# Two adaLN chunks move from TensorE at the norm between two layers to VectorE in the stages before

## The chip, the cores and the metric

The kernel runs on the 8 cores of one Trainium2 chip. Each core has a matrix engine (TensorE, PE in the profile), a vector engine (VectorE, DVE), an activation engine (ScalarE, ACT), GpSimd (POOL) and a queue engine for transfers (SyncE, SP). The metric is the device time of the slowest core in microseconds (us). The cores don't talk to one another: seven of them each compute 74 rows of a prompt, the eighth the 32 rows of a sample with its cached keys.

## What is computed

Two layers of a streaming encoder, each with an RMS norm whose shift, scale and residual gate come from a conditioning vector (adaLN), then a final norm:

```python
cond = jax.nn.silu(c)
for i in range(DEPTH):                                   # DEPTH = 2
    mod = (cond @ w_ada[i] + b_ada[i])[:, None, :]       # 2048 -> 3 * 2048
    shift, scale, gate = jnp.split(mod, 3, axis=-1)
    h = _rmsnorm(x, g_norm[i]) * (1 + scale) + shift
    if i % 2 == 0:
        y, rows = _attn_mixer(h, ...)    # 8 differential heads, 8 latent heads, SiLU gate, output projection
    else:
        y, st = _pool_mixer(h, ...)      # trailing means, a linear map per group, SiLU gate, output projection
    x = x + gate * y
return _rmsnorm(x, g_final), ...
```

All data is float32. The product of `cond` with `w_ada` is one row times a large matrix: 2 layers of 2048 x 6144.

## The kernel before, in words

**Weight stream.** All weights of both layers are cut into 439 units of 128 x 1024 float32 (512 KB). SyncE fetches them in the order of use into a ring of 13 places (line 691); a place is fetched into again when its last user has reported (line 690). For the precise products TensorE needs a unit as a high and a low half: ScalarE writes the high half (line 1021, four places), VectorE the low half (line 1194), and TensorE makes three products. The planner lets these two run ahead of the step at hand by 4 units of the stream (`LEAD`, lines 462 to 477). The look-ahead also stops where the high half's place is still in use. At the step `norm1` and the three before it the look-ahead is held at the value of the step before them (lines 476 and 477).

**Steps.** `build_schedule` writes one list of steps; every engine goes through it in this order and does its share of each step. So the order of the list is the order of each engine's queue.

**adaLN chunks.** The product with `w_ada` is cut into 24 chunks of 512 columns, 8 units each. A chunk of kind `ada` is multiplied by TensorE straight from the raw units, four narrow products side by side in its rows and columns (lines 789 to 797); ScalarE copies the result (line 1028) and TensorE adds the parts and turns them (`expand`, step `modT`, line 864). A chunk of kind `vada` is summed by VectorE: for each unit two instructions of 128 x 512, each times one number per partition (lines 1198 to 1213), and then TensorE adds over the partitions with a column of ones (line 858, "spread" below). VectorE writes the result into `mod` (line 1223). The eight chunks of layer 0's shift and scale and the first of layer 1's shift go by TensorE at the start. Of the 15 that remain (`late[1:]`: layer 1's shift and scale, both gates) 13 are `vada` and two, the last two of layer 1's gate, are `ada` steps at `norm1`.

**Where the sums run.** The list `by_vector` holds 9 items for each `vada` chunk: 8 units, and after the fifth the `expand` of the chunk before. In the projections of layer 0 the share `VADA_EARLY` = 0.55 of it is spread over the 28 heavy units (keys, values, latents; lines 263 to 284), behind each of them. A heavy unit keeps TensorE for 24 matmuls of 512 columns; the light units (queries, gates) between them for 6 of them. The rest is spread over 51 places in the attention stage, three to each iteration of a software pipeline over 16 softmaxes (`fill`, lines 348 to 354): one after the exponential is asked for, one after the turning of the weights, one after the values.

**Around the norm.** After attention come the `out` units (output projection of layer 0), the sums and squares, the step `norm1` (line 407; ScalarE writes the normed rows at line 1154), the two `ada` chunks, and the steps `h1T` (turned, scaled and shifted, lines 1429 and 1431; high half line 1157) and `h1_low` (line 1437), which make the input of layer 1. Then, group by group, the units `u`, `pg`, `grp`, and at the end `pout`.

Of the kernel before, what the change touches and what calls it, by code (L numbers as in the profile page):

```python
# [64 lines left out]
FIRST = 1  # L65
# [46 lines left out]
def build_schedule():  # L112
# [5 lines left out]
    def add(kind, **kw):  # L118
        s = Step(kind, last_unit=n.unit - 1, **kw)
        s.done = n.done  # L120
        steps.append(s)
        return s
# [53 lines left out]
    def lane(kind, bank, **kw):  # L176
        s = add(kind, lane=bank, use=n.lane[bank], **kw)
        n.lane[bank] += 1
        return s

    def row(kind, **kw):
        s = add(kind, **kw)
        s.bank, s.row_turn = next_row(kind)
        return s

    def chunk_units(kind, chunk):
        return [lambda p=p: unit(kind, chunk, p) for p in range(PARTS[kind])]

    def expand(a):

        made = [u for u in steps if u.kind in ("ada", "vada") and u.chunk == a and u.last][0]
        nth = made.nth
        if n.attention:
            s = row("modT", chunk=a, nth=nth)
            s.use = n.by_row
            n.by_row += 1
        else:
            s = lane("modT", 7, chunk=a, nth=nth)
            s.bank = 7
        s.what = made.kind  # L200
        found.expand[made.kind, nth] = s
        return s
# [6 lines left out]
    late = [*SHIFT1, *SCALE1, *GATE0, *GATE1]  # L209
    chunks = [chunk_units("ada", a) for a in late[:FIRST]]  # L210
    by_vector = []
    for n_a, a in enumerate(late[FIRST:-2]):
        items = chunk_units("vada", a)
        items[5:5] = [lambda n_a=n_a: expand(late[n_a + FIRST - 1])]
        by_vector += items
# [163 lines left out]
    def gate_rows_of(a, p, at):  # L379

        if p == at:
            found.turn["gateb", a] = lane("gateb", 7, chunk=a)

    def sums_of(kind, j, p, at=0):

        if j and p == at:
            add("sum", what=kind, chunk=j - 1)
        elif j and p == at + 2:
            add("square_x", what=kind, chunk=j - 1)
# [7 lines left out]
    unit("uv", HEADS // 2 - 1)  # L397
    for j in range(4):
        if j == 1:
            expand(late[-3])  # L400
        first = 0 if j == 3 else 4
        for p in range(first, 8):
            unit("out", j, p)
            gate_rows_of(GATE0[j], p, first)
            sums_of("out", j, p, first)
    last_sums_of("out")
    add("norm1")
    for go in chunk_units("ada", late[-2]):
        go()
    lane("h1T", 7, j=0)  # L410
    lane("h1T", 4, j=1)
    expand(late[-2])
    add("h1_low", j=0)
    for go in chunk_units("ada", late[-1]):
        go()

    between = {0: [lambda: add("h1_low", j=1)], 1: [lambda: lane("h1T", 7, j=2)], 2: [lambda: add("h1_low", j=2)],
               3: [lambda: lane("h1T", 4, j=3)], 4: [lambda: add("h1_low", j=3)]}
# [1 line left out]
    for g in range(4):  # L420
        for p in range(8):
            unit("u", g, p)
            if g == 0:
                for go in between.get(p, []):
                    go()
                if p == 2:
                    expand(late[-1])
            if p == 2:
                while grp:
                    grp.pop(0)()  # L430
            gate_rows_of(GATE1[g], p, 4)
        for p in range(8):
            unit("pg", g, p)
            if p == 2:
                lane("pool", 4, g=g)
        for go in chunk_units("grp", g):
            go()
        grp.append(lambda g=g: lane("yT", 7, g=g))
# [10 lines left out]


PLAN = build_schedule()
STEPS = PLAN.steps
UNITS = PLAN.units
# [1181 lines left out]
```

## Time and profile before

| | us |
|---|---|
| median of 3 runs without a profile | 926.01 |
| lowest and highest of them | 925.96, 927.77 |
| the profiled execution | 918.68 |
| span of its slowest core, first to last instruction | 917.1 |
| spans of the 8 cores | 906.0 to 917.1 |

The stages of the slowest core, in us from the start of its span: norm and first products of layer 0 until about 198, projections until 480, attention until 674, the rest of `out` until 719, the norm between the layers until 741, layer 1 until 906, final norm until 917.

The profile has a page with sums, and views of the trace: windows of time, waits by engine, instructions in order of time, and the chain of waits that ended last. A duration is that of one instruction on its engine. In brackets behind a row stands the engine's idle time just before the instruction and what ended it.

### The profile page before, as it was taken

The page shows a single profiled execution, that of the slowest core. Times are in us where ns is not written, and L with a number is a line of the kernel's source. Part 1 is how long each engine was busy: PE and PEld are TensorE (multiplying, and loading weights), DVE is VectorE, ACT ScalarE, POOL GpSimd, SP SyncE. Part 2 cuts the span into 40 slices and gives each one's busy share as a digit, 9 for nine tenths or more (in the row PEclk, how much of TensorE's full clock was granted, in tenths as well). Part 3 has the DMA queues.
Part 4 walks back from the last instruction along what each step waited for, and adds up shares of the span by engine and source line. Part 5 has one row for each costly group of instructions (what it writes and reads, how often), then busy time and mean ns, then how long its engine had stood idle before and what let it go on. Part 6 is the DMA issues. An engine that isn't in the chain of part 4 may idle for free.

```text
span 917.1 us, 12902 instructions; the slowest of 8 cores (906.0 to 917.1 us)
## 1 busy us (share of the span) xinstructions
PE 767.6 (84%) x4026; PEld 554.2 (60%) x4026; DVE 593.5 (65%) x873; ACT 355.6 (39%) x497; POOL 24.1 (3%) x49
## 2 busy tenths in 40 slices
PE   0568889799899869999986598977999869999995
PEld 0126557577677647766854387666787546777663
DVE  3252342556787686696856755767788457888886
ACT  3121211333334424334212223223336447777773
POOL 2000000200000000000001000000000000000000
PEclk9968998899999979989998667988999879999998
DMA  8999999999999757977967455544679999999992
GB/s 223 320 337 325 328 311 307 297 290 265 315 335 296 267 180 230 329 238 260 302 227 239 140 194 200 178 130 143 219 252 336 323 341 333 330 336 331 334 347 110
DMA packets 68051, 247.62 MB, mean 270 GB/s; under 512 B 8504, under 2 KB 8580, under 8 KB 67032
## 3 DMA queue, kind: packets, MB, share of 16 engines
q1 hardware_dynamic: 64752, 235.12, 77.7%
q0 software_dynamic: 3232, 11.68, 4.7%
q8 instruction: 34, 0.56, 0.2%
q14 instruction: 33, 0.27, 0.1%
HBM read 244.93 MB, written 1.84 MB: 269 GB/s over the span
## 4 chain that ended last, share of the span: by engine, by line
PE 59%; DVE 14%; DMA 11%; issue 7%; ACT 5%; SPq 2%; DVEq 1%; ACTq 0%
PE banks L762 58%; DMA w_raw<-in_weights 11%; DVE vada L1210 5%; DVE w_lo L1194 3%; ACT w_hi L1021 2%; SPq L691 1%; PE banks L774 1%; ACT pd L1106 1%; DVE xT L1263 1%; DVE pd L1377 1%; DVE st L1344 0%; ACT h_hi L1081 0%; DVE st L1341 0%; ACT banks L1056 0%; DVE ckv_p L1287 0%
## 5 line engine op out<-in xcount | busy, mean ns | idle before, releaser
L1194 DVE TENSOR_TENSOR w_lo<-w_raw,w_hi 128x1024 fp32r<-128x1024 f32 x233 | 278.4, 1222 | 100.4 <-ACT w_hi L1021 96.7
L1021 ACT ACTIVATE w_hi<-w_raw 128x1024 fp32r<-128x1024 f32 x233 | 240.7, 1055 | 172.5 <-PE banks L762 85.9
L1210 DVE SCALAR_TENSOR_TENSOR vada<-w_raw,cond,vada 128x512 f32<-128x512 f32 x195 | 146.2, 749 | 15.1 <-issue 0.8
L762 PE MATMUL banks<-h_hi,w_hi 128*128 128x512 f32 (+1 forms) x336 | 137.3, 409 | 14.2 <-DVE w_lo L1194 14.2
L762 PE MATMUL banks<-h_hi,w_lo 128*128 128x512 f32 (+1 forms) x336 | 134.3, 400 | 0.0
L762 PE MATMUL banks<-h_lo,w_hi 128*128 128x512 f32 (+1 forms) x336 | 134.3, 400 | 0.0
L762 PE MATMUL banks<-w_hi,h_hi 128*89 128x512 f32 x240 | 99.5, 414 | 14.6 <-DVE w_lo L1194 10.5
L762 PE MATMUL banks<-w_raw,cond 128*32 128x256 f32 x704 | 60.0, 469 | 54.4 <-DMA w_raw<-in_weights 39.9
L762 PE MATMUL banks<-w_hi,h_lo 128*89 128x512 f32 x240 | 97.0, 404 | 0.0
L762 PE MATMUL banks<-w_lo,h_hi 128*89 128x512 f32 x240 | 96.9, 404 | 0.0
L762 PEld LDWEIGHTS banks<-h_hi,w_hi 128*128 128x128 f32 (+1 forms) x336 | 64.7, 193 | 38.0 <-issue 23.3
L762 PEld LDWEIGHTS banks<-h_hi,w_lo 128*128 128x128 f32 (+1 forms) x336 | 64.2, 191 | 15.3
L762 PEld LDWEIGHTS banks<-h_lo,w_hi 128*128 128x128 f32 (+1 forms) x336 | 64.8, 193 | 14.2
L762 PEld LDWEIGHTS banks<-w_raw,cond 128*32 128x32 f32 x704 | 21.5, 124 | 85.3 <-issue 79.2
L762 PEld LDWEIGHTS banks<-w_hi,h_hi 128*89 128x89 f32 x240 | 38.5, 160 | 35.2 <-issue 20.9
L762 PEld LDWEIGHTS banks<-w_hi,h_lo 128*89 128x89 f32 x240 | 38.4, 160 | 19.3 <-issue 1.6
L762 PEld LDWEIGHTS banks<-w_lo,h_hi 128*89 128x89 f32 x240 | 38.5, 161 | 15.7 <-issue 1.3
L1223 DVE TENSOR_TENSOR mod<-banks,c_biasT 128x4 f32<-128x4 f32 x24 | 3.9, 161 | 64.7 <-PE banks L762 64.4
L762 PE MATMUL banks<-pt,ckv_p 128*128 128x178 f32 x160 | 30.0, 351 | 10.6 <-ACT pt L1120 10.6
L762 PE MATMUL banks<-ckvT,qlp 128*89 128x272 f32 x128 | 33.9, 410 | 4.2 <-ACT oT L1123 2.2
L762 PEld LDWEIGHTS banks<-pt,ckv_p 128*128 128x128 f32 x160 | 28.9, 218 | 11.3 <-issue 11.1
L762 PEld LDWEIGHTS banks<-ckvT,qlp 128*89 128x89 f32 x128 | 20.5, 163 | 13.9 <-issue 5.7
(230 smaller groups left out, 838.8 us busy)
## 6 DMA issues: line engine op xcount, KB each, us to landing
w_raw<-in_weights SPq DMA_DIRECT2D x439, 512.0 KB, 8.4
xT<-in_xT SPq DMA_DIRECT2D x4, 1024.0 KB, 14.5
v_p<-in_given_v POOLq DMA_DIRECT2D x5, 512.0 KB, 27.2
kT<-in_given_k POOLq DMA_DIRECT2D x4, 544.0 KB, 14.4
given_c<-in_given_c POOLq DMA_DIRECT2D x1, 1024.0 KB, 20.5
x<-in_x_rows POOLq DMA_DIRECT2D x1, 712.0 KB, 6.6
scale_b<-in_scale_pool POOLq DMA_DIRECT2D x1, 712.0 KB, 11.5
gfin_b<-in_gfin POOLq DMA_DIRECT2D x1, 712.0 KB, 10.2
```

What stands on the lines that cost most here:

```text
L691: sp.dma_start(raw[:, s.slot], i["weights"][s.unit]).then_inc(raw_in[s.slot], 16)
L762: return pe.matmul(out, lhsT, rhs, start=start, stop=stop)
L774: m = pe.transpose(dst[0:width, q * n_rows:(q + 1) * n_rows], src[:, q * width:(q + 1) * width], c["ident"][0:n_rows, 0:n_rows])
L1021: act.activation(hi[:, w.high], raw[:, w.slot], ACT.Copy).then_inc(w_upper, 1)
L1106: ins = act.activation(halves(pd[0:M, f.buffer, e, 0:NK]), PS[0:M, 2 * e:2 * e + 2, 0:HALF], ACT.Exp, bias=t[:, 2 + e:3 + e], scale=DIFF_S ...
L1194: dve.tensor_tensor(lo[:, w.slot], raw[:, w.slot], hi[:, w.high].bitcast(F32), ALU.subtract).then_inc(w_lower, 1)
L1210: dve.scalar_tensor_tensor(out=acc, in0=w, scalar=cond[:, k:k + 1], in1=acc, op0=ALU.mult, op1=ALU.add).then_inc(vada_sum, 1)
L1223: dve.tensor_tensor(mod[:, which, ks], PS[:, s.bank, 0:4], c["biasT"][:, which, ks], ALU.add).then_inc(free, 1)
L1263: dve.scalar_tensor_tensor(out=xT[:, k], in0=row_mask[:], scalar=mod[:, 0, k:k + 1], in1=xT[:, k], op0=ALU.mult, op1=ALU.add).then_inc(x_s ...
L1377: mine.after(dve.reciprocal(rso, rso))
```

## The change

The list of `vada` chunks gets the two last chunks as well, so that 15 are summed on VectorE. Their 16 units leave the place behind `norm1`, and with them the two `expand` steps there; the last `expand` of all stands at the second column of `out`, where the last but two stood. `VADA_EARLY`, the number of fill places and everything else keep their values, so that the projections and the attention stage take their shares of the longer list.

```diff
-    for n_a, a in enumerate(late[FIRST:-2]):
+    for n_a, a in enumerate(late[FIRST:]):
         items = chunk_units("vada", a)
         items[5:5] = [lambda n_a=n_a: expand(late[n_a + FIRST - 1])]
         by_vector += items
...
         if j == 1:
-            expand(late[-3])
+            expand(late[-1])
...
     add("norm1")
-    for go in chunk_units("ada", late[-2]):
-        go()
     lane("h1T", 7, j=0)
     lane("h1T", 4, j=1)
-    expand(late[-2])
     add("h1_low", j=0)
-    for go in chunk_units("ada", late[-1]):
-        go()
...
-                if p == 2:
-                    expand(late[-1])
```

## Rows read from the trace of the kernel before

**Rows 1.** The page's head and part 1 (busy us, share of span, instructions).
```profile
span 917.1 us, 12902 instructions; the slowest of 8 cores (906.0 to 917.1 us)
...
PE 767.6 (84%) x4026; PEld 554.2 (60%) x4026; DVE 593.5 (65%) x873; ACT 355.6 (39%) x497; POOL 24.1 (3%) x49
```

**Rows 2.** The page's part 4: the chain of waits by line.
```profile
PE banks L762 58%; DMA w_raw<-in_weights 11%; DVE vada L1210 5%; DVE w_lo L1194 3%; ACT w_hi L1021 2%; SPq L691 1%; PE banks L774 1%; ACT pd L1106 1%; DVE xT L1263 1%; DVE pd L1377 1%; DVE st L1344 0%; ACT h_hi L1081 0%; DVE st L1341 0%; ACT banks L1056 0%; DVE ckv_p L1287 0%
```

**Rows 3.** Waits of TensorE, 210 to 480 us (us in total, times, longest).
```profile
PE banks L762 <- DVE w_lo L1194: 15.7, 14, 2.2
```

**Rows 4.** Waits of ScalarE, 225 to 260 us.
```profile
ACT w_hi L1021 <- DMA w_raw<-in_weights: 20.7, 12, 6.1
```

**Rows 5.** Windows: length, PE, PEld, DVE, ACT, POOL, granted clock, DMA share, GB/s.
```profile
225.00:250.00 25.00, 22.80 (x101) 17.34 (x100) 17.63 (x28) 7.80 (x8) 0.74 (x2) 1.00 1.01 305
...
575.00:600.00 25.00, 23.03 (x122) 16.80 (x121) 17.97 (x40) 6.53 (x14) 0.00 (x0) 0.98 0.54 169
...
725.00:750.00 25.00, 17.69 (x109) 10.39 (x110) 10.41 (x15) 10.77 (x16) 0.00 (x0) 0.66 1.02 330
```

**Rows 6.** VectorE in order of time in attention: start, length, instruction.
```profile
582.62 1.60 DVE L1210 SCALAR_TENSOR_TENSOR vada<-w_raw,cond,vada 128x512 f32<-128x512 f32 x2
...
584.49 1.60 DVE L1210 SCALAR_TENSOR_TENSOR vada<-w_raw,cond,vada 128x512 f32<-128x512 f32 x2
...
586.30 0.72 DVE L1344 TENSOR_REDUCE st<-banks 89x1 f32<-89x544 f32 x1
...
631.87 0.72 DVE L1344 TENSOR_REDUCE st<-banks 89x1 f32<-89x544 f32 x1 [0.17 <-DVE mod L1223]
```

**Rows 7.** TensorE in order of time in attention.
```profile
588.31 2.04 PE L762 MATMUL banks<-ckvT,qlp 128*89 128x272 f32 x8 [0.15 <-ACT pm L1110]
```

**Rows 8.** The chain of waits from 712 us, in order of time: start, us.
```profile
722.23 16.02 DMA w_raw<-in_weights
...
741.12 5.39 PE banks L762 x12
...
761.43 13.49 PE banks L762 x62
```

**Rows 9.** All engines in order of time around the norm.
```profile
719.13 0.40 PE L762 MATMUL banks<-w_hi,og_lo 128*89 128x512 f32 x1
...
724.86 2.56 ACT L1154 ACTIVATE pg<-x,ss 89x512 f32<-89x512 f32 x4 [0.35 <-DVE ss L1413]
...
726.33 0.53 DVE L1429 TENSOR_TENSOR h_t<-banks,aff 128x356 f32<-128x356 f32 x1 [1.56 <-PE banks L774]
```

**Rows 10.** The page's part 5: groups with busy us, mean ns, idle before.
```profile
L1194 DVE TENSOR_TENSOR w_lo<-w_raw,w_hi 128x1024 fp32r<-128x1024 f32 x233 | 278.4, 1222 | 100.4 <-ACT w_hi L1021 96.7
L1021 ACT ACTIVATE w_hi<-w_raw 128x1024 fp32r<-128x1024 f32 x233 | 240.7, 1055 | 172.5 <-PE banks L762 85.9
```

**Rows 11.** TensorE in order of time near the end.
```profile
889.03 0.43 PE L762 MATMUL banks<-w_hi,y_hi 128*89 128x512 f32 x1 [0.70 <-DVE w_lo L1194]
```

**Rows 12.** The page's part 6: issues, KB each, median us to landing.
```profile
w_raw<-in_weights SPq DMA_DIRECT2D x439, 512.0 KB, 8.4
```

**Rows 13.** TensorE in order of time: a spread of vector sums.
```profile
693.77 0.95 PE L762 MATMUL banks<-ones,vada 128*128 128x1 f32 x8
```

**Rows 14.** VectorE in order of time behind heavy unit 18.
```profile
389.82 1.23 DVE L1194 TENSOR_TENSOR w_lo<-w_raw,w_hi 128x1024 fp32r<-128x1024 f32 x1 [4.29 <-ACT w_hi L1021]
```

**Rows 15.** TensorE's waits behind heavy units 10, 14, 18 and 22.
```profile
304.06 0.47 PE L762 MATMUL banks<-h_hi,w_hi 128*128 128x512 f32 x1 [1.45 <-DVE w_lo L1194]
...
354.18 0.47 PE L762 MATMUL banks<-h_hi,w_hi 128*128 128x512 f32 x1 [0.90 <-DVE w_lo L1194]
...
391.20 0.44 PE L762 MATMUL banks<-w_hi,h_hi 128*89 128x512 f32 x1 [2.19 <-DVE w_lo L1194]
...
432.33 0.43 PE L762 MATMUL banks<-w_hi,h_hi 128*89 128x512 f32 x1 [0.79 <-DVE w_lo L1194]
...
435.39 0.47 PE L762 MATMUL banks<-h_hi,w_hi 128*128 128x512 f32 x1 [1.46 <-DVE w_lo L1194]
```

## The prediction

> **What bounds the kernel now.** I read the page's span line and the chain of waits first [rows 1, 2]. TensorE's matmul line carries 58% of the chain, the weight transfers 11%, the vector sums of the adaLN chunks (line 1210) 5%, the low halves of the weights (line 1194) 3%. So no engine bounds the whole; the change moves work between stages, and each stage has to be read alone.
>
> In the projections (about 198 to 480 us) TensorE is nearly always busy. It waits for VectorE's low halves 14 times, 15.7 us in all [rows 3], which makes VectorE the second limit. In the first 60 us of this stage the weight stream is the limit: between 225 and 260 us ScalarE waited 20.7 us, in 12 places, for a weight unit to land [rows 4], with the 16 transfer engines full [rows 5]. In the attention stage VectorE sits in the chain where a sum stands between two steps of a softmax: the sums at 582.62 and 584.49 are followed at once by the maximum at 586.30 [rows 6], and TensorE then waits for the exponential that hangs on it [rows 7]. At the norm between the layers the chain runs through a transfer: the first unit of the next projection was asked for at 722.23 and took 16.02 us, because the 16 adaLN units stood ahead of it [rows 8]. TensorE's first "u" matmul comes at 741.12 [rows 8], 21.6 us after the last "out" matmul ended (719.13 + 0.40) [rows 9].
>
> **What goes away at the norm.** Sixteen weight units, 64 groups of tile matmuls, two copies and two spreads leave. The norm itself stays: ScalarE writes the normed rows from 724.86 on, four in 2.56 us, to 727.4 [rows 9]. Then a detail of the planner counts: with no adaLN units in between, the first splits for "u" come into reach of the look-ahead. Units 0 and 1 are split before the norm, beside the last "out" matmuls. Unit 2 is held back by the clamp at lines 476 and 477 and lands ahead of the first h1T step, on ScalarE (1.06 us) and on VectorE (1.22 us) [rows 10]: 727.4 + 1.1 + 1.3 = 729.8. Behind it wait the two h1T steps, two VectorE instructions of 0.53 us each with gaps of 0.1 (2.4 us, to 732.2), ScalarE's high half falls beside the second, and the low half costs 0.53 like the other instructions of this size [rows 9]: 732.8, so TensorE starts "u" near 733.0 instead of 741.1: **-8.1 us**. From there to the end of the first eight units it took 20.3 us (to 761.43 [rows 8]); walking the same steps with splits 3 to 7 between the h1 steps I get 20.7: +0.4. From 761.43 on TensorE ran 62 matmuls in 13.49 us without a gap [rows 8], so the rest of layer 1 is bound by TensorE and moves as a block. One late wait for a weight, 0.70 us at 889.03 [rows 11], should go, since the stream is 16 units ahead: -0.7. Sum **-8.4 us**. Bounds: -11.6 if the split of unit 2 costs nothing, -4 if the h1 steps or the clock eat half.
>
> The clock at this place: the granted mean was 0.66 of full from 725 to 750 us [rows 5], and the first 12 "u" matmuls took 5.39 us, 0.45 each, where the 62 later ones took 0.22 each [rows 8], so they ran at the lower of the two levels (1.2 against 2.4 GHz) after the sparse adaLN matmuls. The Trainium skill ("TensorE: Matmul & The Clock Gate", section "What's actually happening") says the slow clock is the default and that activity releases it, which speaks against emptying TensorE here. The trace agrees about the level, and the sum above is the same with or without the rule, as the stage began slow already; the third rival below is what it would cost if the low level lasted.
>
> **What comes to VectorE.** A sum unit is two instructions and a marker: from 582.62 to 584.49 is 1.87 us [rows 6]. 16 units are 29.9 us of VectorE, 16 x 524 KB of the stream (line 691 [rows 12]) at 330 GB/s, as in 725 to 750 us with full transfer engines [rows 5], is 1.59 us each. Two spreads of vector sums cost TensorE 0.95 us each [rows 13]. Where they go follows from the planner's counts. There are 9 items a chunk (8 units, one spread), 117 before and 135 after. The share 0.55 spread over 27 gives 2.38 and 2.75 per heavy unit; after 28 heavy units 66 and 77 are taken. So the projections get 10 units and a spread more, the attention 6 and a spread. Number the heavy units 0 to 27; every fourth (0, 4, 8, ...) now takes 2 items, all others 3.
>
> *Projections, stream.* Ahead of heavy unit 6 one more sum unit stands in the stream, ahead of unit 7 three more. Where the stream is the limit that is 1.6 to 4.8 us; the transfer engines were full there [rows 5], so I take 4.0, nearer the three units.
>
> *Projections, last parts.* Units 6, 10, ... 26 end a wide tile; ScalarE then stands until TensorE has finished it and copies the tile, and only the splits issued before are ready. The look-ahead is four units and counts sum units: with three sums behind such a unit only one light unit is split ahead. Unit 18 had three sums: VectorE waited 4.29 us for ScalarE before 389.82 [rows 14], and TensorE 2.19 us [rows 15]. Units 10, 14 and 22, with two, show 1.45, 0.90, and 0.79 + 1.46 us [rows 15]. After the change 10, 14 and 22 have three sums and 18 two and a spread. At 2.2 each for three and 1.3 for 18 this is +0.75, +1.3, 0 and -0.9: +1.2 us.
>
> *Projections, the rest.* Seven other heavy units get one item more. VectorE idles there, mostly waiting for ScalarE's high halves, so most of it is hidden: bounds 0 and 7 x 1.87 = 13.1 us. I take 1.3, because three-sum units among the other places (7, 15, 20, 23) stand in front of none of the waits of [rows 15]. If that cover is gone, a late low half stalls TensorE 1:1. With TensorE's extra spread (0.95) the projections cost 4.0 + 1.2 + 1.3 + 0.95 = **+7.5 us**, between 2.5 and 24.
>
> *Attention.* The 51 fill places took one item each; now seven take two (4, 11, 19, 26, 33, 41, 48), and the spreads move. Up to iteration 7 the extra sums meet waits of VectorE on TensorE or swap with a spread: 0.5. At place 26, ahead of the maximum at 586.30, a second sum delays it by 1.87, and TensorE's wait at 588.31 grows by as much [rows 6, 7]: +1.9. At place 33 a spread joins a sum: +0.4. Place 39, a spread until now, ran just ahead of the maximum at 631.87, whose 0.17 us of idle time it ended [rows 6]; it now holds a sum: +1.6. From 636 us on TensorE carries the chain, so places 41 and 48 are hidden. With half of the extra spread on TensorE (0.5) this is **+4.9 us**, between 0 and 12 (6 x 1.87 and TensorE's 0.95).
>
> Sum: +7.5 + 4.9 - 8.4 = **+4.0 us**. The profiled execution took 918.68 us, 1.6 more than its span of 917.1 [rows 1], and would take 922.7; the runs without a profile had a median of 926.01. The working is in differences, so I add the 4.0 to that: **930.0 us**.
>
> **Rivals.** First, the body hides it all: VectorE is idle 35% of the span [rows 1], and the transfer engines were busy 0.54 of the time from 575 to 600 us [rows 5]. Then only the two spreads on TensorE (1.9) and one unit of the stream (1.6) are paid: 926.0 - 8.4 + 3.5 = 921.1, faster. It decides if VectorE, after each burst of sums, reaches the next low half before TensorE needs it. For it speaks that TensorE waits only 15.7 us for low halves [rows 3]; against it the unpadded step from sum to maximum [rows 6] and the full stream at the start [rows 4]. Chance 0.27. Second, VectorE becomes the bound of both stages: 16 x 1.87 = 29.9, the stream's 4.0 and 1.9 of spreads less 8.4 is +27.4, 953.4. For it: a heavy step is some 9.3 us of TensorE, against three low halves of 1.22 [rows 10] and three sums of 1.87, 9.3 us of VectorE before anything else; against it every fourth step has only two. Chance 0.08. Third, the low clock lasts through the eight first "u" units: 36 more matmuls at 0.45 instead of 0.22 are 8.3 us, of which some 2 lie under the h1 waits: +6, 936. Chance 0.06. That the change does nothing isn't possible: the units leave the norm whatever happens elsewhere.
>
> **Numbers.** The forecast, with body costs of 8 to 20 us against 8.4, spans 926 to 938 and has 0.59. A measurement of this kernel can tell about 0.2% (1.9 us) from no change. Faster by more: 0.27, the first rival. Within it: 0.14, the low end of the forecast. Slower: 0.59, the rest of the forecast (0.45) and the other two rivals. The range for 8 in 10 runs from 918 (the first rival with an easier norm) to 940.
>
> **What would show it.** The time from the last "out" to the first "u" matmul should be some 13.5 us, with a split just ahead of the first h1T step. Layer 1 after that should be as long as before. TensorE should start its first attention scores 7 to 8 us later, with longer waits for transfers up to 270 us and longer waits for low halves behind heavy units 10 and 14. From there to the last "out" matmul it should lose 5 us. I am wrong if the scores start within 3 us of before (first rival) or over 15 us later (second), or if "u" starts later than 16 us after "out".

## The result, and the profile after

The kernel with the change takes 936.43 us (median of 4 runs, 935.94 to 936.88), the kernel before 926.89 us (4 runs, 925.96 to 928.60): a ratio of 1.0101, 95% interval 1.0082 to 1.0119. It is slower by 9.5 us where 4.0 were forecast. The profiled execution of the change took 936.88 us, its median; that of the kernel before took 918.68, some 8 us less than its median. So differences of stages between the two profiles are too large by about 8 us in all, and these two profiles don't tell in which stage; where it counts, other runs are used below. In some executions the cores of one half of the chip run longer at a lower clock: the ratios leave these out, the medians of the runs below hold them, and of e3 and e12, whose profiles are such executions, cores 0 to 3 of the other half are read.

The page of the changed kernel, head, part 1 and the chain by line, answers to [rows 1, 2]. Its line numbers are 7 lower (1203 for 1210, 1187 for 1194).

```profile
span 935.2 us, 12750 instructions; the slowest of 8 cores (924.5 to 935.2 us)
PE 766.1 (82%) x3906; PEld 553.1 (59%) x3906; DVE 617.9 (66%) x921; ACT 355.1 (38%) x495; POOL 24.2 (3%) x49
...
PE banks L755 56%; DMA w_raw<-in_weights 11%; DVE vada L1203 7%; DVE w_lo L1187 3%; ACT w_hi L1014 2%; DVE st L1334 1%; SPq L684 1%; PE banks L767 1%; DVE xT L1256 1%; DVE pd L1370 1%; ACT pd L1099 0%; DVE st L1337 0%; ACT h_hi L1074 0%; ACT banks L1049 0%; DVE vada L1200 0%
```

TensorE lost 120 matmul records and is busy as long as before; VectorE got 24 us more. The sums went from 5% to 7% of the chain, the matmuls from 58% to 56%. Such shares don't say where the time went; the stages do.

**The norm.** The chain of waits from 738 us, in order of time (start, us, what):

```profile
749.14 1.28 ACT L1142
...
751.62 1.93 ACT pg L1147 x3
753.55 0.95 ACT w_hi L1014
...
755.74 0.53 DVE h_t L1422
...
758.55 2.85 PE banks L755 x6
...
768.59 5.46 PE banks L755 x20
...
774.11 16.11 PE banks L755 x73
```

The last "out" matmul ended at 745.66, so "u" starts 12.9 us behind it, against 21.6 [rows 8, 9]. The 16.02 us transfer of [rows 8] is gone from this place, and a split (753.55, on ScalarE) stands just ahead of the first h1T step, as forecast.

**The projections.** TensorE in order of time; the brackets are its waits.

```profile
219.57 0.47 PE L755 MATMUL banks<-h_hi,w_hi 128*128 128x512 f32 x1 [4.02 <-DVE w_lo L1187]
...
271.57 0.70 PE L755 MATMUL banks<-w_hi,h_hi 128*89 128x512 f32 x1 [2.24 <-DVE w_lo L1187]
...
293.02 1.84 PE L755 MATMUL banks<-ones,vada 128*128 128x1 f32 x8 [3.72 <-DVE qT L1321]
...
317.33 0.44 PE L755 MATMUL banks<-w_hi,h_hi 128*89 128x512 f32 x1 [2.30 <-DVE w_lo L1187]
...
319.91 0.43 PE L755 MATMUL banks<-w_hi,h_hi 128*89 128x512 f32 x1 [0.95 <-DVE w_lo L1187]
...
322.96 0.47 PE L755 MATMUL banks<-h_hi,w_hi 128*128 128x512 f32 x1 [1.46 <-DVE w_lo L1187]
...
355.56 0.70 PE L755 MATMUL banks<-w_hi,h_hi 128*89 128x512 f32 x1 [7.36 <-DVE w_lo L1187]
...
371.65 0.44 PE L755 MATMUL banks<-w_hi,h_hi 128*89 128x512 f32 x1 [2.19 <-DVE w_lo L1187]
...
374.70 0.47 PE L755 MATMUL banks<-h_hi,w_hi 128*128 128x512 f32 x1 [1.44 <-DVE w_lo L1187]
...
447.59 0.44 PE L755 MATMUL banks<-w_hi,h_hi 128*89 128x512 f32 x1 [2.19 <-DVE w_lo L1187]
...
450.54 0.70 PE L755 MATMUL banks<-w_hi,h_hi 128*89 128x512 f32 x1 [1.07 <-DVE w_lo L1187]
```

Two rows of the kernel before that these answer to:

```profile
336.17 1.84 PE L762 MATMUL banks<-ones,vada 128*128 128x1 f32 x8 [7.47 <-DVE cqT L1325]
...
394.25 0.77 PE L762 MATMUL banks<-h_hi,w_hi 128*128 128x512 f32 x1 [0.61 <-DVE w_lo L1194]
```

Waits of TensorE over this stage (210 to 502 us), which answer to [rows 3]; then windows, which answer to [rows 5] (the granted clock is the third number from the end).

```profile
PE banks L755 <- DVE w_lo L1187: 31.0, 17, 7.4
PE banks L755 <- DVE qT L1321: 3.7, 1, 3.7
```
```profile
210.00:260.00 50.00, 42.79 (x175) 31.89 (x175) 33.40 (x47) 15.64 (x16) 1.09 (x2) 0.90 0.98 277
260.00:300.00 40.00, 33.92 (x141) 25.37 (x140) 25.90 (x41) 14.99 (x30) 0.00 (x0) 0.87 0.91 288
```

The reader should see four things. The waits behind the last parts of wide tiles (271.57, 317.33, 371.65, 447.59: heavy units 6, 10, 14, 22) are there at the 2.2 us each that unit 18 had before [rows 15], but they bring others behind them (0.95, 1.46, 1.44, 1.07), as unit 18 did (0.61 at 394.25). The largest wait, 7.36 us, isn't new: before, a spread stood at that place and waited 7.47 us for the same work of VectorE (336.17), so of the growth from 15.7 to 31.0 us of waits for low halves 7.4 is a change of name. A spread that now stands behind the copy of a query tile (`qT`) waits 3.72 us. And the granted clock, 1.00 in both of these windows before, is 0.90 and 0.87 here.

**The attention stage.** VectorE and then TensorE around place 26, which answer to [rows 6, 7]:

```profile
601.02 1.60 DVE L1203 SCALAR_TENSOR_TENSOR vada<-w_raw,cond,vada 128x512 f32<-128x512 f32 x2
602.89 1.61 DVE L1203 SCALAR_TENSOR_TENSOR vada<-w_raw,cond,vada 128x512 f32<-128x512 f32 x2
604.77 1.60 DVE L1203 SCALAR_TENSOR_TENSOR vada<-w_raw,cond,vada 128x512 f32<-128x512 f32 x2
606.58 0.72 DVE L1337 TENSOR_REDUCE st<-banks 89x1 f32<-89x544 f32 x1
```
```profile
608.59 3.33 PE L755 MATMUL banks<-ckvT,qlp 128*89 128x272 f32 x8 [1.91 <-ACT pm L1103]
```

Three sums where two stood, and TensorE's wait grew from 0.15 to 1.91 us: +1.8, as forecast (+1.9). But the eight matmuls behind it took 3.33 us instead of 2.04 [rows 7]. All eight cores show it: in the 10 us ahead of this place the clock is 1.00 in both kernels; in the changed one it falls to 0.50 behind the wait of 1.9 us, and the eight matmuls take 2.65 to 3.73 us, where before it stayed at 1.00 and they took 2.04 on each core. The wait has a second price, in the clock.

**Stages of all kernels.** From windows of each core: the time, TensorE's busy and idle time, and the granted clock, all as medians over the eight cores, for e3 and e12 over cores 0 to 3. Projections are counted from 200 us to the first attention score, attention to the end of the last "out" matmul, the norm from there to the first "u" matmul. The slowest cores alone, before and after:

```profile
200.00:482.70 282.70, 255.96 (x1143) 192.92 (x1141) 202.13 (x305) 99.13 (x135) 1.09 (x2) 0.97 0.84 269
482.70:719.53 236.83, 201.63 (x1092) 159.03 (x1096) 166.32 (x300) 80.19 (x146) 4.52 (x8) 0.86 0.63 206
```
```profile
200.00:501.84 301.84, 263.47 (x1146) 196.56 (x1145) 216.83 (x337) 99.43 (x135) 1.09 (x2) 0.94 0.86 267
501.84:745.66 243.82, 202.39 (x1096) 158.37 (x1096) 177.93 (x320) 81.96 (x148) 4.53 (x8) 0.85 0.66 215
```

| kernel | projections | busy | idle | clock | attention | busy | idle | clock | norm |
|---|---|---|---|---|---|---|---|---|---|
| before | 276.5 | 252.1 | 25.1 | 0.98 | 232.9 | 198.0 | 34.9 | 0.86 | 22.5 |
| e8, before once more | 285.1 | 260.0 | 24.9 | 0.97 | 234.5 | 199.2 | 34.5 | 0.86 | 21.8 |
| the change | 296.8 | 258.8 | 38.4 | 0.96 | 243.8 | 204.9 | 39.1 | 0.84 | 12.9 |
| e1, two chunks left out | 277.7 | 251.2 | 26.2 | 0.98 | 234.2 | 199.4 | 34.5 | 0.86 | 12.5 |
| e2, all added to attention | 281.3 | 250.8 | 29.7 | 0.97 | 261.8 | 210.9 | 51.2 | 0.82 | 12.9 |
| e3, all added to projections | 308.1 | 261.3 | 47.2 | 0.95 | 235.0 | 200.8 | 34.2 | 0.84 | 12.9 |
| e4, sums cut (projections) | 291.0 | 254.9 | 34.6 | 0.98 | 246.4 | 209.0 | 37.0 | 0.82 | 12.9 |
| e5, look-ahead | 290.6 | 258.0 | 32.1 | 0.95 | 245.3 | 204.4 | 41.0 | 0.84 | 12.9 |
| e6, look-ahead, before | 278.0 | 253.9 | 22.8 | 0.96 | 239.5 | 203.3 | 35.9 | 0.84 | 21.9 |
| e7, transfers cut (projections) | 284.5 | 253.8 | 30.8 | 0.97 | 242.0 | 203.2 | 39.0 | 0.84 | 12.7 |
| e10, both cut (projections) | 284.4 | 254.9 | 30.7 | 0.97 | 245.4 | 208.9 | 36.5 | 0.82 | 12.7 |
| e9, sums cut (attention) | 298.5 | 260.5 | 37.6 | 0.96 | 239.9 | 207.8 | 32.1 | 0.83 | 12.9 |
| e12, both cut (attention) | 298.6 | 264.3 | 33.1 | 0.93 | 232.4 | 198.5 | 33.8 | 0.86 | 12.7 |
| e11, four chunks on TensorE | 270.9 | 250.1 | 20.1 | 0.99 | 226.5 | 202.0 | 23.6 | 0.91 | 20.2 |

The projections grew by 20.3 us, 13.3 of it idle time of TensorE and 6.7 busy time; attention by 10.9, 4.2 idle and 6.9 busy. TensorE's work there is that of before but for one spread of 0.95 us [rows 13] in the projections and about half of one in attention, so most of the added busy time is the same matmuls at a lower granted clock. How much of it the change makes is another question. In e8 the kernel before itself takes 285.1 us for the projections, 8.6 more than in its first profile, at the same idle time and 7.9 us more busy time: from 210 to 260 us its cores 0 to 3 were granted 0.81 to 0.89. So the busy time of the projections moves by about 8 us with nothing changed, while their idle time repeats (25.1, 24.9, and 26.2 in e1). In attention three profiles with 13 chunks show 198.0, 199.2 and 199.4 us of busy time against 204.9, though single cores of e8 lie between 196.8 and 215.3. The idle columns are the safer measure.

### The profile page after: what moved, and what is told of

Read it like the earlier page. It is cut to its first block, busy times and chain, and to the rows that moved or that the text cites. A ratio compares the mean times of both kernels' runs of the same rounds, so it can differ in the third digit from the quotient of the medians.

```text
span 935.2 us, 12750 instructions; the slowest of 8 cores (924.5 to 935.2 us)
## 1 busy us (share of the span) xinstructions
PE 766.1 (82%) x3906; PEld 553.1 (59%) x3906; DVE 617.9 (66%) x921; ACT 355.1 (38%) x495; POOL 24.2 (3%) x49
## 4 chain that ended last, share of the span: by engine, by line
PE 56%; DVE 17%; DMA 11%; issue 8%; ACT 5%; SPq 1%; DVEq 1%; ACTq 0%
PE banks L755 56%; DMA w_raw<-in_weights 11%; DVE vada L1203 7%; DVE w_lo L1187 3%; ACT w_hi L1014 2%; DVE st L1334 1%; SPq L684 1%; PE banks L767 1%; DVE xT L1256 1%; DVE pd L1370 1%; ACT pd L1099 0%; DVE st L1337 0%; ACT h_hi L1074 0%; ACT banks L1049 0%; DVE vada L1200 0%
## 5 line engine op out<-in xcount | busy, mean ns | idle before, releaser
L1203 DVE SCALAR_TENSOR_TENSOR vada<-w_raw,cond,vada 128x512 f32<-128x512 f32 x225 | 168.7, 750 | 17.0 <-DVE mod L1216 1.0
L755 PE MATMUL banks<-w_raw,cond 128*32 128x256 f32 x576 | 48.5, 457 | 52.8 <-DMA w_raw<-in_weights 38.3
L755 PEld LDWEIGHTS banks<-w_hi,h_hi 128*89 128x89 f32 x240 | 39.1, 163 | 50.6 <-issue 36.7
L755 PEld LDWEIGHTS banks<-w_raw,cond 128*32 128x32 f32 x576 | 16.8, 120 | 78.2 <-issue 73.1
L755 PEld LDWEIGHTS banks<-pt,ckv_p 128*128 128x128 f32 x160 | 29.7, 223 | 14.1 <-issue 13.9
## 6 DMA issues: line engine op xcount, KB each, us to landing
kT<-in_given_k POOLq DMA_DIRECT2D x4, 544.0 KB, 13.3
```

The costliest lines, as they stand in the source:

```text
L755: return pe.matmul(out, lhsT, rhs, start=start, stop=stop)
L1203: dve.scalar_tensor_tensor(out=acc, in0=w, scalar=cond[:, k:k + 1], in1=acc, op0=ALU.mult, op1=ALU.add).then_inc(vada_sum, 1)
```

## The experiments

**e1, the two chunks left out.** Tells the gain at the norm from the price in the body: 13 chunks are summed as before, and nothing stands at the norm.

```diff
-    for n_a, a in enumerate(late[FIRST:]):
+    for n_a, a in enumerate(late[FIRST:-2]):
...
-            expand(late[-1])
+            expand(late[-3])
```

> The changed kernel without the last two adaLN chunks: 13 chunks are summed on VectorE as before and nothing stands at the norm (the last two columns of layer 1's gate then repeat the first two, so a part of the computation is left out). Measures what leaving the norm gives back, without a cost in the stages before. If the body pays for the two chunks (theory V: VectorE's time; theory S: the weight stream): about 11 us under before, 916, and some 20 us under the changed kernel. If the norm gives back little and the body costs little: 924 to 927.

Measured: 910.76 us, ratio 0.9890 (0.9830 to 0.9949). Leaving the norm gives 1.1%, 10.2 us of 924.8, where the forecast had 8.4. Against the change's 1.0101 the body costs 2.11%, 19.5 us by the ratios, with some 6 us either way; the forecast had 12.4. The sizes of the two parts are thus told without the profile of before. Both stages of the body come out here as in that profile (277.7 and 234.2), but this profile too is of the shortest of e1's six executions (906.48).

**e2 and e3, another share.** Where is a sum unit cheaper? `VADA_EARLY` moves whole shares of the list: with 0.477 the projections hold 66 items, as before the change, and attention 69; with 0.601 it is 84 and 51.

```diff
-VADA_EARLY = 0.55
+VADA_EARLY = 0.477
```
```diff
-VADA_EARLY = 0.55
+VADA_EARLY = 0.601
```

> The changed kernel with the share of the projections at 0.477 instead of 0.55: the projections take 66 items as in the kernel before, attention takes all 18 that were added. Theory V (each sum costs its own VectorE time, 1.87 us, in either stage): same as the changed kernel within 4 us, 932 to 940, the projections shorter by 15 to 20 us and attention longer by as much. Theory S (the full weight stream of the projections is what the added units pay for, while attention has transfer engines to spare): 920 to 926, attention longer by 5 us at most.

> The changed kernel with the share at 0.601: attention takes 51 items as in the kernel before, the projections take all 18 that were added. Theory V: 932 to 940, projections longer than in the changed kernel by 11 to 14 us, attention shorter by 11. Theory S: 942 to 950, projections longer by 14 us and attention shorter by less than 5.

Measured: e2 936.53 us, ratio 1.0155 (1.0115 to 1.0195); e3 944.1 us, ratio 1.0189 (1.0129 to 1.0249). 18 items more, 16 units and two spreads, cost attention 28.9 us in e2 and the projections 31.6 us in e3, against the kernel before: 1.8 and 2.0 us a unit. (The granted clock of e3's profile was low, 0.95 in the projections, so its 31.6 is an upper figure.) Neither stage has room, and neither of the two other shares helps. The price a unit is near the 1.87 us that VectorE needs for one [rows 6], which looks like an engine at its bound. The next runs show that it isn't.

**e4, the sums cut in the projections.** The 16 units of chunks 0 and 4 keep their transfers, waits, markers and spreads; all multiplications but a chunk's first are cut to 8 of 512 columns.

```diff
-                        w = raw[:, s.slot, kk * COL:(kk + 1) * COL]
+                        n_col = 8 if s.nth in (0, 4) and k else COL
+                        w, acc = raw[:, s.slot, kk * COL:kk * COL + n_col], vada[:, s.nth % 2, 0:n_col]
```

> The changed kernel with the multiplications of two adaLN chunks in the projections (the first and the fifth of the list, 16 units) cut to 8 of 512 columns (a part of the computation is left out); their transfers, their places in the ring and in the look-ahead, and all waits stay. Takes some 24 us of VectorE out of the projections. Theory V: the projections end 15 to 24 us earlier than in the changed kernel, 913 to 921. Theory S, and a third theory L (the split look-ahead, which counts units): no change over 4 us, 932 to 937.

Measured: 946.05 us, ratio 1.0142 (1.0073 to 1.0211), on a chip with much scatter. In the profile VectorE's work in the projections falls to 200.3 us (median), that of the kernel before (200.2), and yet the stage takes 291.0, only 5.8 less than with the change. TensorE's waits for low halves are hardly less (198 to 493 us):

```profile
PE banks L755 <- DVE w_lo L1187: 29.8, 20, 7.4
```

TensorE's idle time fell from 38.4 to 34.6 us. So VectorE's time is the smaller part of what the projections pay for: most of the low halves come late though VectorE has no more work than before.

**e7 and e10, transfers cut, and both.** In e7 the same 16 units are brought and summed on 16 of 128 partitions, with VectorE's instructions as long as before (1.58 us for two, against 1.60). In e10 the sums are cut as in e4 as well.

```diff
+                cut = 16 if s.kind == "vada" and s.nth in (0, 4) else P
-                sp.dma_start(raw[:, s.slot], i["weights"][s.unit]).then_inc(raw_in[s.slot], 16)
+                sp.dma_start(raw[0:cut, s.slot], i["weights"][s.unit, 0:cut]).then_inc(raw_in[s.slot], 16)
```

> The changed kernel, where the units of the first and the fifth chunk summed on VectorE are fetched, and summed, for 16 of 128 partitions only (a part of the computation is left out; an instruction takes the same time on 16 partitions). It takes 14 units' worth of transfers, some 22 us of the stream, out of the projections, half of it in the first 40 us; VectorE's instructions and the look-ahead stay. Theory S: projections 8 to 15 us shorter than in the changed kernel. Theories L and V: within 4 us of it.

> The changed kernel with both cuts in the projections for the first and the fifth chunk (transfers of 16 of 128 partitions, multiplications of 8 of 512 columns; a part of the computation is left out), the steps, the ring and the look-ahead as they are. The transfers alone gave 12 us, the multiplications alone 6. If stream and VectorE are separate prices that add up: projections 17 to 20 us shorter than in the changed kernel, at 477 to 480. If the same stalls only change their cause: 12 to 14 us shorter, at 483 to 485. If each alone uncovers the other: more than 24 us shorter, under 473.

Measured: e7 927.74 us, ratio 0.9970 (0.9906 to 1.0034); e10 925.54 us, ratio 0.9995 (0.9982 to 1.0008). The stage takes 284.5 and 284.4 us: without the transfers of these 16 units (10 were added) 12.3 of the 20.3 us are gone, and cutting their sums as well gives nothing more. By the ratios the two cuts give back 12.1 and 9.8 us. Of the 12.3, 7.6 are idle time; the other 5.0 are busy time and within what e8 shows for one kernel. Of the 13.3 us of idle time that the change added, 5.6 come with neither transfers nor sums of these units. TensorE in e10, in order of time:

```profile
262.93 0.44 PE L756 MATMUL banks<-w_hi,h_hi 128*89 128x512 f32 x1 [2.25 <-DVE w_lo L1189]
...
307.31 0.44 PE L756 MATMUL banks<-w_hi,h_hi 128*89 128x512 f32 x1 [2.30 <-DVE w_lo L1189]
...
309.88 0.44 PE L756 MATMUL banks<-w_hi,h_hi 128*89 128x512 f32 x1 [0.95 <-DVE w_lo L1189]
...
312.94 0.47 PE L756 MATMUL banks<-h_hi,w_hi 128*128 128x512 f32 x1 [1.46 <-DVE w_lo L1189]
...
361.06 0.44 PE L756 MATMUL banks<-w_hi,h_hi 128*89 128x512 f32 x1 [2.19 <-DVE w_lo L1189]
...
363.04 0.47 PE L756 MATMUL banks<-h_hi,w_hi 128*128 128x512 f32 x1 [0.38 <-DVE w_lo L1189]
...
435.87 0.44 PE L756 MATMUL banks<-w_hi,h_hi 128*89 128x512 f32 x1 [2.19 <-DVE w_lo L1189]
```

Before 262 us there is no wait for a low half left: the 4.02 at 219.57 and those after it were the stream's. From there on the first waits behind the last parts are those of the change to the hundredth (2.30, 0.95, 1.46, 2.19). Behind units 6, 10 and 22 that says little, since the sums there belong to chunks that weren't cut. Behind unit 14 they belong to chunk 4: with an eighth of the bytes and next to no sums the first wait is still 2.19 us (361.06), and the second falls from 1.44 to 0.38; with the transfers alone cut it is 1.43. So the first wait there depends on neither duration, which leaves the order, that is how many places of the list the sum units take up in the look-ahead; the second takes VectorE's sums too.

TensorE's idle time in the projections by what it waits for (us, medians over the cores):

| | before | e8 | the change | e4 | e7 | e10 |
|---|---|---|---|---|---|---|
| low halves, to the end of unit 6 | 2.5 | 1.5 | 6.4 | 4.4 | 0.2 | 0.0 |
| low halves behind units 6, 10, 14, 18, 22 | 7.2 | 8.2 | 15.2 | 15.4 | 16.6 | 15.5 |
| low halves elsewhere | 4.0 | 4.1 | 2.1 | 2.0 | 2.0 | 2.0 |
| a spread behind `qT` | 0.0 | 0.0 | 3.7 | 2.7 | 1.1 | 2.2 |
| the one wait of 7.4 | 7.5 | 7.5 | 7.4 | 7.4 | 7.4 | 7.4 |

The change added 3.9 us at the stream, 8.0 behind the last parts and 3.7 at a spread, and took 1.9 away elsewhere. The cuts take away the stream's waits, also those of before, and a part of the spread's, and leave those behind the last parts.

**e5 and e6, the look-ahead.** If the count makes these waits, a look-ahead that passes over sum units (up to seven places) should take them away. `REACH` numbers the units of the stream without the summed ones. e6 does the same to the kernel before.

```diff
-        while splits < len(SPLITS) and SPLITS[splits].unit <= s.last_unit + ahead:
+        while splits < len(SPLITS) and SPLITS[splits].unit <= s.last_unit + 7 and REACH[SPLITS[splits].unit] <= REACH.get(s.last_unit, -1) + ahead:
```

> The changed kernel with a look-ahead of the splits that doesn't count the units summed on VectorE (still 4 units of the others, and at most 7 in all). Theory L (the added sums push the next weights out of the look-ahead, so TensorE waits for low halves behind the last part of each wide tile): the waits of 1.4 to 2.3 us behind those units go, projections 8 to 15 us shorter than in the changed kernel, 921 to 929. Theory S (the weight stream) and theory V (VectorE's time): no change over 3 us in the projections, 933 to 938.

> The kernel before with the same look-ahead. Theory L: the smaller number of such waits goes too, 2 to 6 us off the projections, 920 to 925 against 926. Theory S or V: within 2 us of before.

Measured: e5 946.38 us, ratio 1.0081 (1.0015 to 1.0147); e6 932.64 us, ratio 1.0023 (0.9955 to 1.0090). On the change it takes 6.2 us out of the projections, all of it idle time (38.4 to 32.1). Every wait behind units 6, 10, 14, 18 and 22 is gone (15.2 us to 0.0). The profile of e5 (198 to 494 us) shows the waits for low halves halved, others in their place, and ScalarE waiting for transfers more than with the change (61.2 us in 198 to 502 us):

```profile
PE banks L759 <- DVE w_lo L1191: 14.8, 5, 6.2
PE banks L771 <- DVE v_p L1282: 6.6, 3, 5.2
PE banks L759 <- DVE qT L1325: 6.1, 1, 6.1
```
```profile
ACT w_hi L1018 <- DMA w_raw<-in_weights: 82.1, 45, 5.8
```

The 6.1 us behind `qT` are a spread's. So the count is the cause of these waits, and more than half of what they cost moves to other waits when they are taken away. In e6 they go as well (7.2 us to 0.0), the idle time falls by only 2.4 us, and no gain in time can be measured: the old list, with fewer sums behind a last part, hardly suffered from them.

**e8, the kernel before once more,** against itself, for the scatter of that chip.

> The kernel before, unchanged, for a second profiled execution: how far the lengths of the stages move between executions of one kernel. Expected under any theory: the ratio is 1 within 0.5%, the projections end within 4 us of the first profile's median over the cores, attention and the norm within 2 us.

Measured: 935.63 us beside 936.42 (no edit). Attention took 234.5 us as the median of the cores, 1.6 more than in the first profile of before. The projections didn't come within the 4 us that were expected: 285.1 us, 8.6 longer, nearly all of it busy time at a lower clock. Set against this profile the change costs the projections 11.7 us and not 20.3; 13.5 us of idle time are added either way.

**e9 and e12, the same cuts in attention.** e9 cuts the sums of the 16 units of chunks 9 and 12, e12 their transfers as well. The edits are those of e4 and e7, with `(9, 12)` for `(0, 4)`.

> The changed kernel with the multiplications of two adaLN chunks that lie in the attention stage (the tenth and the thirteenth of the list, 16 units) cut to 8 of 512 columns (a part of the computation is left out); transfers, ring, look-ahead and waits stay. Takes some 24 us of VectorE out of attention. Theory V for this stage: attention 17 to 24 us shorter than the 243.8 us of the changed kernel. If the ring or the order of the steps were the cause instead: shorter by less than 6.

> The change, with the 16 units of two chunks that are summed in the attention stage brought as 16 of 128 partitions, and all their multiplications but the first of a chunk cut to 8 of 512 columns; steps, waits, markers and spreads stay, and the gate columns of these chunks come out of an eighth of the sums. With the cut sums alone the attention stage took 239.9 us, against 243.8 for the change and 232.9 for the kernel before. Theory T (the transfers of the added units set the price here too): 233 to 236 us, time some 5 us under that with the cut sums, about 1.003 of the kernel before. Theory D (the steps themselves, their place in every engine's order and the spreads, set the rest): 239 to 241 us, no change against the cut sums, about 1.009.

Measured: e9 933.45 us, ratio 1.0089 (1.0056 to 1.0121), attention 239.9 us; e12 954.34 us on a chip where the kernel before took 950.6, ratio 1.0014 (0.9982 to 1.0046), attention 232.4 us on cores 0 to 3 (231.6 to 240.2). In e9 TensorE's idle time fell from 39.1 to 32.1 us, below that of the kernel before, and VectorE had to wait longer for TensorE. The busy time rose from 204.9 to 207.8 at a clock of 0.83: three of the seven microseconds were given back. With the transfers gone too (e12) the stage is as long as before, as the expectation for transfers had it, but not by idle time (33.8): the busy time is 198.5 us. In e4 and e10, whose attention stage is that of the change, it was 209.0 and 208.9, so a difference of this size comes without any edit there, and it isn't shown that the transfers have a part in it. The two ratios come from two chips.

Nor do these two runs reach what the change added. The sums at places 26 and 39 belong to chunks 11 and 13, which neither run cuts, and the waits there stay: 1.91 us, and 7.57 in e9 and 7.22 in e12 where the kernel before has 0.15 and 5.0. What fell in e9 is a wait that the kernel before has as well, from 5.84 (5.50 before) to 2.69 us. Both runs cut 16 units where the change added 6, so VectorE's work (162.1 and 161.8 us) is even less than before (166.3). The cores of e12 show why a median hides something. The whole attention stage of two cores, core 0 and core 1, and under each the stretch in which they part:

```profile
493.58:725.33 231.75, 197.88 (x1096) 154.62 (x1096) 161.75 (x320) 82.09 (x148) 4.52 (x8) 0.87 0.63 206
...
513.60:533.60 20.00, 15.16 (x68) 11.23 (x69) 12.60 (x41) 5.57 (x16) 0.54 (x1) 0.50 0.50 168
533.60:553.60 20.00, 17.73 (x134) 15.62 (x134) 12.87 (x25) 6.41 (x18) 0.00 (x0) 0.84 0.87 306
```
```profile
500.72:740.90 240.18, 207.73 (x1096) 163.34 (x1096) 161.93 (x320) 82.47 (x148) 4.52 (x8) 0.83 0.61 200
...
520.70:540.70 20.00, 13.42 (x62) 9.75 (x62) 12.82 (x40) 5.53 (x15) 0.54 (x1) 0.55 0.54 176
540.70:560.70 20.00, 19.86 (x97) 17.04 (x97) 9.58 (x20) 3.70 (x10) 0.00 (x0) 0.51 0.65 221
```

The same 1096 matmuls and about the same idle time (33.9 and 32.5 us), yet 8.4 us between them, nearly all of it clock. Both cores come out of a sparse stretch at the lower level (0.50 and 0.55); on core 0 the clock rose in the next 20 us and 134 matmuls ran, on core 1 it stayed at 0.51 for 97. The Trainium skill ("TensorE: Matmul & The Clock Gate", section "What's actually happening") says that the throttled clock is the default and activity releases it. Core 0's stretch agrees; core 1's doesn't show it, as TensorE was busy for 19.86 of the 20 us at 0.51. Why only one core came up isn't shown. It isn't a matter of this run alone: in e1 core 0 took 231.4 us at 0.86 and core 4 238.0 at 0.83.

**e11, the other way round.** If sum units cost more in the body than a chunk on TensorE does, fewer should be summed. From the kernel before: 11 chunks on VectorE, three on TensorE in iterations 9, 11 and 13 of attention, eight units in one go with the `expand` an iteration later, and one behind the last "out" unit.

```diff
-    for n_a, a in enumerate(late[FIRST:-2]):
+    for n_a, a in enumerate(late[FIRST:-4]):
...
+        if i in (9, 11, 13):
+            for go in chunk_units("ada", late[-4 + (9, 11, 13).index(i)]):
+                go()
+        if i - 1 in (9, 11, 13):
+            expand(late[-4 + (9, 11, 13).index(i - 1)])
...
+    for go in chunk_units("ada", late[-1]):
+        go()
     last_sums_of("out")
     add("norm1")
-    for go in chunk_units("ada", late[-2]):
-        go()
```

> A version of its own, from the kernel before: 11 chunks on VectorE, four on TensorE: three of those in the attention stage, all 8 units of a chunk in one go at iterations 9, 11 and 13, and one between the last out unit and the sums ahead of the norm. If a sum unit costs the stages before the norm about 2 us and a chunk on TensorE in attention 5 to 6 us: projections 12 to 18 us shorter than before, attention within 6 us of before, the norm 8 to 10 us shorter: 900 to 912 against 926. If the price of the sums was only a matter of where they stand: 918 to 926.

Measured: 901.6 us beside 925.84, ratio 0.9746 (0.9729 to 0.9762): faster than both kernels. Head and part 1 of its page:

```profile
span 900.6 us, 13054 instructions; the slowest of 8 cores (885.9 to 900.6 us)
...
PE 764.5 (85%) x4146; PEld 552.3 (61%) x4146; DVE 569.8 (63%) x825; ACT 356.9 (40%) x499; POOL 24.1 (3%) x49
```

TensorE has 120 matmul records more than before and is busy for 3 us less. In attention its idle time fell from 34.9 to 23.6 us, its busy time rose from 198.0 to 202.0, and the granted clock rose from 0.86 to 0.91; the projections gained 5.7 us, and the norm still takes 20.2. The run also takes 9 summed units out of the projections and 7 out of attention, so it doesn't tell what filling the gaps is worth by itself.

## Why the prediction was right in direction and short in size

**The norm: right.** Forecast 8.4 us; the stage went from 22.5 to 12.9 us, to the first "u" matmul 12.9 us behind "out" where 13.5 were forecast, and e1 puts the whole gain at 10.2. Two smaller terms missed. No lengthening of the first eight "u" units (forecast +0.4) shows: from the first "u" to the first "pout" matmul it took 117.5 us instead of 119.2 (medians). The late stall of [rows 11] stayed: from 850 to 925 us TensorE still waited twice, 1.9 us, for low halves, so the -0.7 wasn't earned.

**Projections, the stream: right as idle time.** Forecast 4.0, between 1.6 and 4.8. The waits for low halves up to the end of unit 6 grew by 3.9 us. The 12.3 us that e7 gives back are an upper figure, as it cuts 16 units where 10 were added: it takes away the 2.5 us of such waits that the kernel before had too, 2.7 of a spread's wait, and 5.0 of busy time. The prediction had no price for the clock in this stage; e8 leaves open whether it needed one.

**Projections, last parts: mechanism right, size far off; this is the term that failed most.** Forecast +1.2: 0.75, 1.3 and 0 behind units 10, 14 and 22, and -0.9 behind 18. Measured in the two traces: 10 went from 1.45 to 4.71 (2.30 + 0.95 + 1.46), 14 from 0.90 to 3.63, 22 from 2.25 to 3.26, 18 from 2.80 (2.19 + 0.61) to none, and unit 6 shows 2.24 that the forecast didn't have, though it names unit 6 among the last parts and the counts give it three sums. That is 3.26 + 2.73 + 1.01 - 2.80 + 2.24 = 6.4 us; over all cores it is 8.0. "At 2.2 each for three" took a stall to be one wait; behind a last part the next one or two units are late as well, since their splits also start only then. e5 shows that the count makes these waits.

**Projections, the spread: a term without its wait.** "TensorE's extra spread (0.95)" priced its own matmuls. One of the spreads, moved by the longer list, now waits 3.7 us behind the copy of a query tile, on all eight cores. Waits elsewhere fell by 1.9 us.

**Projections, the rest: right that VectorE's time is mostly hidden there.** Forecast 1.3; e4 takes 3.8 us of idle time and e10 no more than e7, so the sums of 16 units cost up to 3.8 us while the transfers are there and nothing without them.

**Attention: the waits right, the clock missing.** Forecast 4.9, of which 0.5 is the spread; TensorE's idle time grew by 4.2, place 26 by 1.8 of the forecast 1.9, and the wait behind place 39 from 5.0 to 7.57 where 1.6 more were forecast. The other 6.9 us are busy time: a step that the prediction didn't have. Behind the wait at place 26 it is seen at work on every core; how much of the 6.9 is the change's is known less well, as e4 and e10 had 4 us more with the same attention stage. Its third rival spoke of the clock at the norm alone, where the low level didn't last: 6 matmuls in 2.85 us from 758.55, then 20 in 5.46 and 73 in 16.11.

**The sum.** By the ratios the norm gave 1.8 us more than forecast (10.2 for 8.4) and the body cost 7.1 more (19.5 for 12.4). The first error hides a part of the second; that the total is only 5.5 us off is in part luck.

**The rivals.** The first (the body hides all, 921.1) is refuted by the change's time and by e1. The second (VectorE becomes the bound, 953.4) named the price a unit of e2 and e3 nearly right, 1.8 to 2.0 us, for a wrong reason in the projections: VectorE's time can go (e4) and most of the price stays. The scores started 20.3 us later than in the first profile of before, beyond the 15 that the forecast gave as the sign of this rival, and 11.7 us later than in e8; that sign didn't tell the two apart.

**What stays open.** How the 8 us by which the profile of before lies under its median are spread over the stages: e8 puts them into the projections' busy time, but that is one execution. What lets the clock of one core come up and not that of another (e12). What the transfers of the added units cost in attention. And a unit's whole price there: 16 units more cost 28.9 us (e2), of which 16.3 are idle time, and no run cuts the sums at the places where the waits arise.

## What to carry to other kernels

A piece of work moved to an engine with idle time is paid by all that it takes along: its transfers in a stream that others wait for, its places in a look-ahead that counts units, and the waits that it puts into an engine's order. Price these one by one, and cut each alone and all together to see which is paid; cut it at the places where the waits arise, since a cut elsewhere can shorten a stage without touching them (e9). When everything cut at a place leaves its wait, it is the order. Run the old kernel again before a small difference of one stage is believed, and look at idle and busy time apart (e8). Where a new wait idles TensorE, look at the granted clock behind it and at the length of the next matmuls, since the wait may cost about as much again. And before matrix work is taken off TensorE, try to put more of it into TensorE's gaps: with three chunks there attention took 4 us more busy time and 11 less idle time, with 7 summed units fewer (e11).

## What the runs showed of the hardware that was not expected

- The same matmuls took 3.33 us instead of 2.04 behind a wait of 1.91 us (place 26); on all eight cores the clock fell from 1.00 to 0.50 there, after 10 us at 1.00. Two cores with the same program, the same instructions and about the same idle time differ by 8.4 us in one stage, nearly all of it by the granted clock (0.87 and 0.83, e12).
- The kernel before, run again, took 8.6 us more for the projections at the same idle time, by the granted clock (e8).
- With 120 more matmul records TensorE's busy time over the span fell from 767.6 us [rows 1] to 764.5 (e11), and the granted clock in attention rose from 0.86 to 0.91.
- Cutting seven eighths of the bytes of 16 units, 16 x 512 KB [rows 12], gave the projections 12.3 us, 7.6 of it idle time, though the transfer engines' mean share there fell only from 0.86 to 0.80 (e7).
